# Dilated queries and keys: reordering moved from VectorE's stores to TensorE's reads

**Profile.** How to read it: one execution, slowest core, us unless ns; L and a number is a source line. 1 busy time by engine, 2 the same in 40 slices (tenths; PEclk the granted TensorE clock), 3 DMA queues, 4 the chain that set the end, 5 groups by cost and what they waited for, 6 DMA issues and landing times. The chain is left out here.

```text
span 1757.1 us, 37187 instructions
## 1 busy us (share of the span) xinstructions
PE 1667.7 (95%) x16023; PEld 1115.4 (63%) x16023; DVE 650.0 (37%) x1617; ACT 416.3 (24%) x937; POOL 177.5 (10%) x219
## 2 busy tenths in 40 slices
PE   5999999999999998999999999999999999999892
PEld 3444445898777776644444445567787787777772
DVE  4533332001767666766555365551011001000003
ACT  4100000002666666510100003121221221212122
POOL 1205000000111110000000000011111111111110
PEclk9999999999999999999999999989999999999996
DMA  9874224121011007424443172179999999999975
GB/s 341 257 228 112 73 84 147 38 100 42 8 39 44 32 2 236 131 90 129 140 126 93 25 287 86 59 309 396 388 393 402 396 396 400 394 392 391 393 290 210
DMA packets 155456, 355.74 MB, mean 202 GB/s; under 512 B 15519, under 2 KB 94999, under 8 KB 138875
## 3 DMA queue, kind: packets, MB, share of 16 engines
q1 hardware_dynamic: 128112, 303.14, 46.3%
q0 software_dynamic: 13456, 27.93, 6.0%
q10 hardware_dynamic: 13724, 22.27, 3.6%
HBM read 321.58 MB, written 47.13 MB: 210 GB/s over the span
## 5 line engine op out<-in xcount | busy, mean ns | idle before, releaser
L2589 PE MATMUL psum<-sb_m_xT,sb_m_ring 128*64 128x64 f32 (+1 forms) x4096 | 177.0, 244 | 3.8 <-issue 2.8
L2589 PEld LDWEIGHTS psum<-sb_m_xT,sb_m_ring 128*64 128x64 f32 x4096 | 168.0, 137 | 18.5 <-issue 16.1
L2485 DVE TENSOR_TENSOR sb_m_hT<-psum,sb_m_sg 128x128 f32<-128x128 f32 (+1 forms) x64 | 22.1, 346 | 352.3 <-ACT sb_m_sg L2364 352.3
L2364 ACT ACTIVATE sb_m_sg<-psum 128x128 f32<-128x128 f32 (+1 forms) x64 | 20.5, 321 | 418.2 <-PE psum L2589 418.2
L2589 PE MATMUL psum<-sb_m_xT,sb_front 128*64 128x64 f32 (+1 forms) x2560 | 110.5, 243 | 9.3 <-DMA sb_front<-in_exp_w_dram 4.4
L2589 PEld LDWEIGHTS psum<-sb_m_xT,sb_front 128*64 128x64 f32 x2560 | 103.9, 139 | 18.7 <-issue 17.2
L748 PE MATMUL psum<-sb_vD,sb_room 128*128 128x512 f32 x240 | 104.7, 592 | 0.2 <-DVE sb_vD L685 0.2
L2351 ACT ACTIVATE sb_m_xT<-psum,sb_rowmod 128x64 f32<-128x64 f32 (+1 forms) x256 | 84.8, 437 | 41.5 <-PE psum L2577 41.5
L1008 ACT ACTIVATE sb_d_probs<-sb_d_probs,sb_d_nmax 128x640 f32<-128x640 f32 (+7 forms) x128 | 92.9, 735 | 1.5 <-DVE sb_d_nmax L1048 1.0
L780 PE MATMUL psum<-sb_b_wvd,sb_rows 128*128 128x256 f32 x384 | 88.9, 393 | 0.0
L780 PEld LDWEIGHTS psum<-sb_b_wvd,sb_rows 128*128 128x128 f32 x384 | 84.9, 286 | 3.3
(11 more groups left out here) (365 smaller groups left out, 2485.7 us busy)
## 6 DMA issues: line engine op xcount, KB each, us to landing
sb_m_ring<-in_exp_w_dram SPq DMA_DIRECT2D x48, 2048.0 KB, 30.9
sb_front<-in_exp_w_dram SPq DMA_DIRECT2D x30, 2048.0 KB, 16.0
sb_rows<-in_exp_w_dram SPq DMA_DIRECT2D x18, 2048.0 KB
sb_g_ada<-in_ada_w_dram SPq DMA_DIRECT2D x16, 1024.0 KB, 5.3
d_qk<-sb_n_b_sel ACTq DMA_DIRECT2D x20, 512.0 KB, 3.1
sb_front<-in_w_in_dram SPq DMA_DIRECT2D x16, 512.0 KB, 5.4
sb_front<-d_qk SPq DMA_DIRECT2D x15, 512.0 KB, 7.7
sb_n_b_sel<-in_w_in_dram SPq DMA_DIRECT2D x10, 512.0 KB, 8.9
```

Source lines behind the costliest of these rows:

```text
L2589: mm = pe.matmul(k.psum[part, c // 2, col:col + w], views[which][:, kk, c * P + CAPS * h:c * P + CAPS * (h + 1)], x[:, kk, 0:w], start=(kk ...
```

**Starting point.**

| | before |
|---|---|
| median of 3 runs | 1759.77 us (1758.86 to 1761.87) |
| the profiled execution | 1758.86 us, span 1757.1 us |
| granted TensorE clock, mean | 0.985 |
| TensorE matmul (PE) busy | 1667.7 us (95%) |
| TensorE weight load (PEld) busy | 1115.4 us (63%) |
| VectorE (DVE) busy | 650.0 us (37%) |
| ScalarE (ACT) busy | 416.3 us (24%) |
| GpSimd (POOL) busy | 177.5 us (10%) |

**Reference program.**

```python
DIL_PAIRS = ((128, 1), (512, 4), (2048, 16))       # (window, dilation d) of each group
def sub(a):                                        # the stride-d subsequence
    return a.reshape(B, S // d, d, *a.shape[2:]).swapaxes(1, 2).reshape(B * d, S // d, *a.shape[2:])
o, lse = banded_attention(sub(q[:, :, g])[:, :, :, None], sub(k[:, :, g]), sub(v[:, :, g]),
                          window // d, tbl[:, g, :, None], d)
```

**Change tried.** For groups 1 and 2 VectorE's four writes of a pair lose the reordering: all pairs are written to the stage buffers, and so to DRAM, in token order. The scores of the dilated stage now pick the tokens of a slot by a strided view of the queries (the weights of the matmul) and of the keys (its moving data). `dilated_tokens`, which was there before, gives the stride: 4 for group 1, 8 for group 2. The bytes loaded and stored, the number of matmuls, their shapes and all waits stay.

```diff
--- before.py
+++ after.py
@@ -527,17 +527,6 @@
         m1, u2, u5, u3 = (room[:, 6 * KD * P + i * BANK:6 * KD * P + (i + 1) * BANK] for i in range(4))
         w1c = room[:, 0:2 * LP * CMP_HID].rearrange("p (a l n) -> p a l n", a=2, l=LP)
         w2c = room[:, 2 * LP * CMP_HID:].rearrange("p (a c d) -> p a c d", a=2, c=2)
-        in_slots = {R_DQ + 2 * P: 1, R_DK + 2 * P: 1, R_DQ + 4 * P: 2, R_DK + 4 * P: 2}
-
-        def rows_out(x, b, row):
-
-            flat = stage[x].rearrange("p a b -> p (a b)")
-            if row not in in_slots:
-                return flat[:, b * BANK:(b + 1) * BANK], lambda t: t
-            if in_slots[row] == 1:
-                return (flat.rearrange("p (r b j) -> p b j r", r=4, b=2)[:, b], lambda t: t.rearrange("p (j r) -> p j r", r=4))
-            return (flat.rearrange("p (w b j) -> p b j w", w=8, b=2)[:, b], lambda t: t.rearrange("p (j w) -> p j w", w=8))
-
         half_k = KD // 2 * BANK
         vflat = vD[:, :, :, :, :].rearrange("p g t h d -> p (g t h d)")
         tok = [vflat[:, i * half_k:(i + 1) * half_k].rearrange("p (k t) -> p k t", k=KD // 2) for i in range(3)] + [
@@ -689,17 +678,11 @@
             for g, (col, col2, row, scale) in enumerate(pairs):
                 add = lambda dst, i, src: dve.scalar_tensor_tensor(dst, k.psum[:, bank(g, i), :], scale, src,
                                                                    ALU.mult, ALU.add).then_inc(s_used, 1)
-
-                def store(x, b, i, src):
-                    dst, split = rows_out(x, b, row)
-                    dve.scalar_tensor_tensor(dst, split(k.psum[:, bank(g, i), :]), scale, split(src), ALU.mult, ALU.add
-                                             ).then_inc(s_used, 1)
-
                 dve.wait_ge(s_m1, g + 1)
                 dve.wait_ge(s_done, done(g, M2))
                 if g >= 1:
                     dve.wait_ge(s_store[0], 16 * g)
-                store(0, 0, M2, m1)
+                add(stage[0][:, 0, :], M2, m1)
                 dve.wait_ge(s_done, done(g, M6))
                 if g >= 1:
                     dve.wait_ge(s_used, used(g - 1, C21))
@@ -711,15 +694,15 @@
                 dve.wait_ge(s_done, done(g, M7))
                 if g >= 1:
                     dve.wait_ge(s_store[1], 16 * g)
-                store(1, 1, M7, u5)
+                add(stage[1][:, 1, :], M7, u5)
                 add(u3, M7, u2)
                 if g + 1 < npairs:
                     weight_sums(g + 1)
                 dve.wait_ge(s_done, done(g, M3))
-                store(0, 1, M3, u5)
+                add(stage[0][:, 1, :], M3, u5)
                 dve.wait_ge(s_used, used(g, U3))
                 dve.wait_ge(s_done, done(g, M4))
-                store(1, 0, M4, u3)
+                add(stage[1][:, 0, :], M4, u3)
             for n, (s, t) in enumerate(vjobs):
                 if n == OUT_AT:
                     dve.wait_ge(s_zero, 3)
@@ -1112,8 +1095,14 @@
 
         def score_keys(s, m, half):
             n, slot = steps[s]
-            slot = slot + m
-            return keys[n][half, (slot + 1 - ntiles(s, m)) * P:(slot + 1) * P]
+            g, slot = sets[n][1], slot + m
+            mine = keys[n][half, :]
+            if g == 0:
+                return mine[:, (slot + 1 - ntiles(s, m)) * P:(slot + 1) * P]
+            if g == 1:
+                r = slot // 2
+                return mine[:, r:r + (S if ntiles(s, m) == 2 else S // 2) - 3:4]
+            return dilated_tokens(g, slot)(mine)
 
         def score_bias(s, m, x):
             b = bias[steps[s][0]]
@@ -1173,7 +1162,7 @@
                         for x in range(2):
                             half = slice(DH * x, DH * (x + 1))
                             pe.matmul(k.psum[:, 2 * (s % 2) + x, 2 * P * m:2 * P * m + ntiles(s, m) * P],
-                                      q[n][half, (slot + m) * P:(slot + m + 1) * P],
+                                      dilated_tokens(sets[n][1], slot + m)(q[n][half, :]),
                                       score_keys(s, m, half), start=True, stop=True).then_inc(s_scores, 1)
                 v = s - 1
                 if 0 <= v < NS:
```

**Outcome.** Slower: a run takes 0.51% more time than it did.

| | before | after |
|---|---|---|
| median | 1759.32 us (6 runs) | 1767.64 us (6 runs) |
| ratio to before, 95% interval | | 1.0051 [1.0035, 1.0067] |
| span of the profiled execution | 1757.1 us | 1765.9 us |
| VectorE busy | 650.0 us | 644.1 us |
| dilated stage, first score of group 1 to last score step | 48.87 us | 57.81 us |

The kernel became slower by half a per cent, 8.3 us between the medians. All 37 executions of the kernel after on record have a median of 1768.34 us.

A forecast was written before the change was run, and what follows sets the result against it. It took TensorE's strided loads in the dilated attention's stride-8 steps as the cost on the path, with VectorE's stores off it: 8 x 0.6 = 4.8 us, 1759.8 + 4.8 = 1764.6 us; predicted 1764.5 us, between 1759.0 and 1773.0.

The forecast's parts named there:

- VectorE's shorter stores gain nothing.: Stores after the projections' products: 16 x 0.36 = 5.8 us less VectorE work, none on the path; credited 0 to 1 us.
- The rival: Projections: shorter stores free the products' banks earlier, strided reads cost nothing; up to 5.8 us, 1754 us; chance of faster 0.07.
- Stride 4 is free.: Dilated attention, operands at stride 4: weight load takes 190 ns, as straight, so no added cost.
- At stride 8 a step's scores grow by 0.6 us or more, and part is hidden.: Stride-8 score steps: loads grow 4 x 0.144 = 0.6 us; partly hidden by ScalarE waits; 0.3 to 1.0 us a step.
- The weight load is the priced term, a slower moving read an addition.: Stride-8 scores: 144 ns more for one load of queries; a slower moving read of keys would add, given no size.
- The delay reaches the end.: Last dilated set is at stride 8 and the merge waits for its result, so 4.8 us should reach the end.

**Why the prediction was right on the direction and wrong on where the time came from.**

The main cause of the slower kernel is that TensorE reads float32 operands at a stride of 16 or 32 bytes more slowly than straight ones, and that the short score matmuls cannot hide it: a step's eight score matmuls went from 0.93 to 1.75 us in group 1 (stride 4) and from 0.72 to 1.32 us in group 2 (stride 8), and the dilated stage from 48.87 to 57.81 us, 8.9 us, which is the whole loss (8.3 us between the medians, 1.0051 [1.0035, 1.0067]). The 8.9 us are read from the traces; the times fix the loss less closely, as 19 further executions of the kernel before (median 1762.27 us) and all 37 of the kernel after (1768.34 us) lie 6.1 us apart.

- *VectorE's shorter stores gain nothing.* Right. VectorE's busy time fell by 5.9 us, but TensorE's stretch from the first undisturbed product to the first value product is 223.17 us before, after, and with the straight stores alone. The rival, that the stores free the products' banks earlier, falls with that.
- *Stride 4 is free.* Wrong, and the largest miss: group 1, put at 0 us, lost 2 x 3.3 = 6.6 of the 8.9 us. It was a misreading of the trace of the kernel before. The rows of the value projection were split at 341 and 374 us as if these were the borders of the groups; but the stretch from 341.9 to 374.9 us is mostly group 0, read straight, and its median of 190 ns is that of the straight loads, while the maximum of 332 ns in the same row is the stride-4 load. Cut within the groups, the loads of that kernel (ns min/median/max) were:

```profile
L780 PEld LDWEIGHTS psum<-sb_b_wvd,sb_rows x90: 186/190/190, 342.3 to 362.8; 128*128 128x128 f32 x90
...
L780 PEld LDWEIGHTS psum<-sb_b_wvd,sb_rows x112: 330/332/332, 365.7 to 391.8; 128*128 128x128 f32 x112
...
L780 PEld LDWEIGHTS psum<-sb_b_wvd,sb_rows x118: 334/336/338, 394.9 to 422.8; 128*128 128x128 f32 x118
```

  Stride 1, 4 and 8: the cost comes with stride 4, and stride 8 adds 4 ns.
- *At stride 8 a step's scores grow by 0.6 us or more, and part is hidden.* The growth came out at the lower end, 0.60 us, but those 0.6 us were reckoned for the loads alone, which by themselves gave 0.50 us. The hidden part was taken too small. 8 x 0.6 = 4.8 us were forecast as what is seen, and 2.3 us were seen: within each set the four steps lost 0.58, 0.40, 0.19 and 0.00 us, because TensorE had been waiting for ScalarE's exponentials there and the longer scores fill that wait. TensorE's waits for them fell from 3.7 to 1.6 us in the stage.
- *The weight load is the priced term, a slower moving read an addition.* Over the stage the order is the other way round. With the keys alone strided the stage lost 6.9 us and the kernel took 1.0045 [1.0029, 1.0061] of before; with the queries alone strided it lost 4.8 us, ratio 1.0013 [0.9998, 1.0028]. In the steps at stride 8, the only ones that were priced, the two are about even: a step grew by 0.46 us with the keys alone and by 0.50 us with the queries alone. Load and matmul overlap, so both together cost 8.9 and not 11.7 us.
- *The delay reaches the end.* Right: the merge starts 8.21 us after the last score step in both kernels, and the profiled spans differ by 8.8 us.

So it was in part luck that the 1764.5 us that were forecast came near 1767.64 us: they came from two errors of opposite sign, a group left out (6.6 us) and a group counted twice too high (4.8 instead of 2.3 us).

The same strided loads cost little in the value projection, but not nothing. There a load stands beside a matmul of 256 columns on the full array. 112 loads at stride 4 lie 26.1 us apart from first to last, 0.235 us each, and the 32 straight ones from 320.5 to 327.2 us lie 0.216 us apart: of the 142 ns by which a load grows, 19 are seen. In the scores the eight loads of a step had 0.52 us in all before and took 1.02 us after, with matmuls of half the rows that follow each other at some 90 ns; there the queries alone added 48 to 63 ns for each load. The two places differ in columns and in rows, and no run separates these.

The Trainium skill's page SBUF — State Buffer (section "Door 1: The DMA port swizzle") says that SBUF has lines of 16 bytes and that at least two accesses must fall into a line for full bandwidth. The traces agree as far as they go: with the keys alone strided, two float32 to a line (stride 2) cost 0.02 us a step, one to a line 0.68 us (stride 4) and 0.46 us (stride 8). The page also gives 4 float32 as the stride that is free; here a stride of 4 float32 is the one that costs, and the measurement decides. That the lines are the mechanism is the page's account; the runs show only where the cost begins.

**What to carry to other kernels.**

A reordering that looks wasteful on an engine with idle time (here 5.9 us of VectorE, all of it hidden) can be the cheap place for it: before moving it into TensorE's operands, look whether the matmuls there are long enough to hide a slower read: 256 columns on a full array hid all but 19 of 142 ns of a strided load, 128 columns on half an array far less. In these runs a float32 operand of TensorE at a stride of 16 or 32 bytes costs; at 8 bytes, measured for the moving operand alone, it hardly does. And when a row is to stand for one variant of a line, its minimum and maximum have to agree: a row of 186/190/332 holds two.

**What was not expected of the hardware.**

- The step is between 8 and 16 bytes, for moving data in the scores (0.95 us for the eight matmuls of a step with the keys at stride 2, 1.61 us at stride 4) and, between 4 and 16 bytes, for weights (190 and 332 ns); twice the stride again adds little (336 ns).
- Moving data pay as well as weights, and by the column: with straight weights, keys at stride 8 add 0.46 us to eight matmuls of 128 columns (1024 columns, 0.45 ns each), and keys at stride 4 add 0.68 us to four of 128 and four of 256 (1536 columns, 0.44 ns each).
- The costs of the two operands do not add up: 0.68 and 0.38 us alone, 0.82 us together in a step of group 1; 0.46 and 0.50 us alone, 0.60 us together in a step of group 2.
